# The memory attention's scores, transposes and values in other turns of the prompt attention

## The edit

Block 0's scores go from turn 9 to turn 8. Block 1's transposes go from turn 13 to turn 14 and its values from turn 14 to turn 15. In turn 14 TensorE makes the scores of the last piece (piece 19) before it transposes piece 15, and not after. ScalarE's copy of the gated memory outputs, which needs both blocks, goes from turn 15 to turn 16.

```diff
-PHASES = {0: (None, 0), 1: (None, 1), 5: (None, 2), 9: (0, 3), 10: (0, 4), 11: (0, 5), 12: (1, 3), 13: (1, 4), 14: (1, 5)}
+PHASES = {0: (None, 0), 1: (None, 1), 5: (None, 2), 8: (0, 3), 10: (0, 4), 11: (0, 5), 12: (1, 3), 14: (1, 4), 15: (1, 5)}
+PRODUCT_FIRST = 14
...
                 if x == FILLED - 1:
                     out.high_weights(act, 1)
+                if x == FILLED:
                     act.wait_ge(mem_ok, 2)
                     act.copy(out.mem_h[:, :, :], cat[:, HEADS:, :]).then_inc(out.mem_hi_ok, 1)
...
                 values(x)
+                if x == PRODUCT_FIRST:
+                    for y in UPCOMING[x]:
+                        product(y)
                 if x + 1 < len(SLOT):
                     turn(x + 1)
...
-                for y in UPCOMING[x]:
-                    product(y)
+                if x != PRODUCT_FIRST:
+                    for y in UPCOMING[x]:
+                        product(y)
                 u, p = PHASES.get(x, (None, None))
                 if u is not None:
                     of_block(u, p)
```

## The program it belongs to

```python
def blk(args):                       # mla_prompt, per block of queries
    ql, qp, i = args
    s = jnp.einsum('bqhc,bkc->bhqk', ql, ckv) + jnp.einsum('bqhr,bkr->bhqk', qp, kpe)
    ...
    p = jax.nn.softmax(s, axis=-1).astype(ckv.dtype)
    return jnp.einsum('bhqk,bkc->bqhc', p, ckv)

def mem_attend(q, mk, mv):
    s = jnp.einsum('bthd,bmhd->bhtm', q, mk).astype(jnp.float32) * MEM_SCALE
    p = jax.nn.softmax(s, axis=-1).astype(mv.dtype)
    return jnp.einsum('bhtm,bmhd->bthd', p, mv).reshape(B, T, MEM_W)

cat = jnp.concatenate([ret, mla, mem_o], axis=-1) * jax.nn.silu(gate)
return h + cat @ w_out
```

## Where the time went without the edit

| | |
|---|---|
| time, median of 3 runs | 651.87 us (648.88 to 726.08) |
| the profiled execution's own time | 650.76 us |
| its span, the slowest core (core 4) | 649.0 us (636.0 to 649.0 over the cores) |
| TensorE matmul (PE) busy | 606.7 us, 93% |
| VectorE (DVE) busy | 334.0 us, 51% |
| ScalarE (ACT) busy | 221.8 us, 34% |
| GpSimd (POOL) busy | 188.5 us, 29% |
| attention stage on core 4 | from about 491 us to the end |

### Profiler output for the unedited kernel

The page is one execution under the profiler, slowest core; times in us unless marked ns, Lnnn a source line. Parts: engine busy times, 40 slices in busy tenths (PEclk is TensorE's granted clock), DMA queues, the critical chain, the costliest instruction groups (busy, mean ns, idle before and its releaser), DMA issues. The chain is left out here.

```text
span 649.0 us, 12443 instructions; the slowest of 8 cores (636.0 to 649.0 us)
## 1 busy us (share of the span) xinstructions
PE 606.7 (93%) x5039; PEld 503.2 (78%) x5039; DVE 334.0 (51%) x674; ACT 221.8 (34%) x453; POOL 188.5 (29%) x236
## 2 busy tenths in 40 slices
PE   2998989999999999999999999999977899998994
PEld 2998979668878787878788778887864688887882
DVE  3657458936445356544454455446225323432595
ACT  5335546233323222332233123223213533426432
POOL 1048120214144234241444242423015342004101
PEclk9999989999999999999999999999986989999998
DMA  7989937693345253435453533350049940015301
GB/s 215 282 241 297 263 130 221 177 278 116 98 166 179 94 178 113 134 111 179 167 178 96 175 96 132 135 178 20 23 106 277 300 173 1 1 34 194 98 1 65
DMA packets 41202, 96.03 MB, mean 148 GB/s; under 512 B 6966, under 2 KB 23096, under 8 KB 38842
## 3 DMA queue, kind: packets, MB, share of 16 engines
q1 hardware_dynamic: 37562, 74.27, 37.4%
q0 software_dynamic: 3584, 20.97, 9.4%
HBM read 85.25 MB, written 9.98 MB: 147 GB/s over the span
## 5 line engine op out<-in xcount | busy, mean ns | idle before, releaser
L191 PE MATMUL first_ps<-kv_high,first_xh 128*128 128x512 f32 (+1 forms) x192 | 73.9, 385 | 0.0
L191 PE MATMUL first_ps<-kv_high,kv_xh 128*128 128x512 f32 (+1 forms) x192 | 72.4, 377 | 0.0
L192 PE MATMUL first_ps<-kv_low,first_xh 128*128 128x512 f32 (+1 forms) x192 | 71.6, 373 | 0.0
L193 PE MATMUL first_ps<-kv_high,first_xl 128*128 128x512 f32 (+1 forms) x192 | 71.5, 372 | 0.0
L192 PE MATMUL first_ps<-kv_low,kv_xh 128*128 128x512 f32 (+1 forms) x192 | 70.3, 366 | 0.0
L193 PE MATMUL first_ps<-kv_high,kv_xl 128*128 128x512 f32 (+1 forms) x192 | 70.3, 366 | 0.0
L191 PE MATMUL first_ps<-op_xh,op_wh 128*128 128x258 f32 x184 | 56.7, 308 | 11.6 <-DVE op_wl L403 11.5
L192 PE MATMUL first_ps<-op_xl,op_wh 128*128 128x258 f32 x184 | 53.0, 288 | 0.0
L193 PE MATMUL first_ps<-op_xh,op_wl 128*128 128x258 f32 x184 | 52.9, 287 | 0.0
L403 DVE TENSOR_TENSOR op_wl<-raw,op_wh 128x1024 fp32r<-128x1024 f32 x23 | 30.6, 1332 | 33.1 <-ACT op_wh L330 33.0
L1076 ACT ACTIVATE kv_v<-first_ps,kv_of_block 128x512 f32<-128x512 f32 x16 | 11.0, 688 | 101.3 <-PE first_ps L193 101.3
(11 more groups left out here) (359 smaller groups left out, 1341.9 us busy)
## 6 DMA issues: line engine op xcount, KB each, us to landing
raw<-w_tiles SPq DMA_DIRECT2D x23, 512.0 KB, 6.7
first_rows<-x_rows SPq DMA_DIRECT2D x16, 512.0 KB
out_w<-w_out SPq DMA_DIRECT2D x12, 512.0 KB, 7.6
first_xr<-x_t SPq DMA_DIRECT2D x8, 512.0 KB, 5.2
kv_xr<-x_t SPq DMA_DIRECT2D x8, 512.0 KB, 5.7
late_keys<-s_keys SPq DMA_DIRECT2D x8, 384.0 KB, 7.7
kv_rot<-rot_all SPq DMA_DIRECT2D x16, 144.0 KB, 3.4
mid_w_mem_keys<-w_mem SPq DMA_DIRECT2D x4, 512.0 KB, 8.5
```

Source lines behind the costliest of these rows:

```text
L191: pe.matmul(out, high_w, high_x, start=start, stop=False)
L192: pe.matmul(out, high_w, low_x, start=False, stop=False)
L193: return pe.matmul(out, low_w, high_x, start=False, stop=stop)
```

## On the chip

The edit cost 0.74% of the run time.

| | before | after |
|---|---|---|
| median, all runs | 652.21 us (8 runs) | 655.57 us (8 runs) |
| ratio of the times, after to before | | 1.0074, 95% interval 1.0053 to 1.0096 |
| profiled execution | 650.76 us | 655.06 us |
| span, slowest core | 649.0 us (core 4) | 653.3 us (core 2) |
| TensorE (PE) busy, share of that span | 606.7 us, 93% | 605.8 us, 93% |

A forecast was written before the change was run, and what follows sets the result against it. The prediction took TensorE to bound the kernel, except for short waits on the two softmaxes. 3.5 us lost at block 0 less 0.9 won at block 1 gave 2.6 us lost: 654 us, from 650 to 659.

The forecast's parts named there:

- VectorE held, the exponential late: Block 0's softmax holds VectorE ahead of the last piece's mask; transposes needing the exponential go at 565.8, not 561.60: 4.2 us added.
- Block 0's loss of 3.5 us: Block 0's scores in turn 8: 4.2 us added by the late exponential, the old 0.71 us wait hidden; about 3.5 us lost.
- a lower clock: TensorE's clock after the longer wait: could fall and add one or two us, beyond the 2.6 us sum.
- Block 1's gain of 0.9 us: Block 1: piece 19's scores and the transposes almost exchange places; its values cover turn 16's 0.7 us copy wait; 0.9 us won.
- The strongest way to the other side: VectorE reaches the range's last mask in time, all four waits vanish, about 648.5 us; faster by over 2% got 0.01.
- the four waits that were to vanish: TensorE's waits in these turns, 0.71, 0.92, 1.16 and 0.68 us, all gone if VectorE reaches the last mask in time.

## Looking back

### Why the prediction was right, and where its sum was short

The prediction was a small loss: 654 us, from 650 to 659. The kernel took 655.57 us. The direction and the mechanism held; the sum, 2.6 us lost, was too small. The traces show 3.4 to 3.6 us lost on every core between the end of piece 13's scores, in turn 8, and the first product behind the 20 turns, and the times 4.8 us (ratio 1.0074, 1.0053 to 1.0096).

- **The main cause.** Moving block 0's scores and softmax one turn earlier puts a wait of VectorE for ScalarE (2.00 us), the scaling of the probabilities (1.23 us) and the sample's output part (1.28 us) ahead of the mask of the range's last piece. TensorE then waits 2.83 us for the exponential that needs that mask. With that move alone the kernel took 1.0055 of the time before (1.0029 to 1.0081) and that stretch 53.3 to 53.6 us in place of 48.8. With all of the change, and the mask alone put ahead of the end of the softmax in VectorE's list, the wait was gone and the kernel took 0.9989 (0.9955 to 1.0022).
- **VectorE held, the exponential late.** Forecast: the transposes that need the exponential go 4.2 us later. From the end of piece 13's scores, in turn 8, they came after 10.67 us (549.44 to 560.11), before after 6.69 us (554.91 to 561.60): 3.98 us later. This term was right within 0.2 us.
- **Block 0's loss of 3.5 us: the term that was mis-sized.** It measured 4.6 to 4.8 us. Missing was what comes behind the wait: TensorE went on at its lower clock, 0.61 granted on the mean of 4.1 us on core 4, so that the step from piece 11's transposes to block 0's took 4.01 us where 2.69 us of work stood before (3.40 less the wait of 0.71). The prediction named a lower clock as one or two us that could come on top, and left it out of the sum; here it was 1.3 to 1.5 us, on all 8 cores. With useless matmuls in the wait the clock stayed at 1.00, and the part of the stretch up to block 0's transposes was 13.3 us in place of 14.7 (10.1 before the change).
- **Block 1's gain of 0.9 us.** In the trace of the kernel after it was 1.1 to 1.2 us on all cores, by the exchange as forecast: the last scores (1.15 us) now run ahead of the exponential of range 6 and the block's transposes behind it, and the wait of 0.68 us in turn 16 is gone. The waits of 0.92 and 1.16 us ahead of it became one of 2.10. But the gain is not safe. The longer wait stands at the edge of a second loss of clock: with block 0 back in turn 9 the same wait of 2.10 us left 3 cores at 47.7 us and sent 5 to 51 us, and the kernel took 0.9998 of the time before (0.9972 to 1.0025). With that wait filled by useless matmuls all 8 cores took 47.7 us, and the ratio was 0.9984 (0.9962 to 1.0006).
- **The strongest way to the other side**, 648.5 us if VectorE came to the mask in time. With the mask put ahead of the end of the softmax it did come in time, and the kernel took 0.9989 of the time before. Two of the four waits that were to vanish had others in their place: 0.73 us for ScalarE's copy of piece 10, behind block 0's exponentials in ScalarE's own list, and the wait of turn 14, now 2.10 us.
- **Open.** The stretch explains 3.5 of the 4.8 us, which lies at the lower edge of the interval. With both waits filled it explains 2.0 of 3.8 us (ratio 1.0058, 1.0036 to 1.0079), and there the mean span of the 8 cores grew by 2.4 us (1.7 to 3.1), so most of the rest lies with the slowest core alone. Cores that lose the clock in turn 14 in other executions may be a part of it (none did in the profiled one, 3 of 8 did with only the first wait filled). Another difference between cores lies ahead of the stretch, where both kernels do the same work: on 3 of 8 cores before and on 6 of 8 after, values, transposes and scores of an early turn ran slowly (granted clock 0.60 from 524 to 528 us on core 4 before), and from the first turn's transposes to the end of piece 13's scores these cores took 50.7 us, the others 49.1. How the rest is made up of these isn't shown.

### What to carry to other kernels

A table that moves a phase by one turn moves it in every engine's list; follow each list, and look for a wait on another engine that comes to stand ahead of something the critical engine needs. A two-step chain (reduce, wait for another engine, scale) is better split, with the urgent work between the halves: here that took back 4.2 of 4.6 us. And price a longer wait of TensorE with what follows it: 2.83 us idle cost another 1.3 to 1.5 us of slow matmuls.

### What the runs showed of the hardware

**The clock after a wait.** In turn 14 of the kernel before, a wait of TensorE of 1.16 us left the clock alone on all 8 cores. Behind 0.73 and 2.83 us, with the values of one piece between them, it fell on all 8 cores, and so it did with block 0's move alone. Behind 2.10 us in turn 14 it fell on none of 8 cores in the kernel after, on 5 with block 0 back, on 1 with the mask ahead and on 3 with the first wait filled, though the work around the wait was the same. In an early turn, which the change leaves as it was, it fell on 3 of 8 cores before and on 6 of 8 after. It fell to the lower of two levels: matmuls of 512 columns came every 0.42 us and not every 0.23. By the Trainium skill, "TensorE: Matmul & The Clock Gate" (What's actually happening), the gate that follows the engine's activity passes only the two levels of 1.2 and 2.4 GHz; the pace of the matmuls agrees. By the same section of the Trainium skill, the window in which that activity is watched runs free of the kernel's start; that this is why the same wait fares differently from core to core, no run here shows.

**Two subtractions that block each other.** On the cores that lost the clock in turn 14, another 1.5 to 1.7 us went to a wait for VectorE. Timeline of VectorE on core 0 of the kernel with block 0 back in turn 9:

```profile
589.10 1.22 DVE L1604 TENSOR_TENSOR out_wl<-out_w,out_wh 128x1024 fp32r<-128x1024 f32 x1
```

Timeline of GpSimd on the same core:

```profile
586.45 2.40 POOL L1799 TENSOR_TENSOR out_ret_l<-keep_cat_ret,out_ret_h 128x1024 fp32r<-128x1024 f32 x1 [24.02 <-ACT out_ret_h L1896]
589.10 3.46 POOL L1604 TENSOR_TENSOR out_wl<-out_w,out_wh 128x1024 fp32r<-128x1024 f32 x1 [0.26 <-ACT out_wh L1600]
```

Timeline of VectorE on core 3:

```profile
596.67 2.87 DVE L1604 TENSOR_TENSOR out_wl<-out_w,out_wh 128x1024 fp32r<-128x1024 f32 x1
```

Timeline of GpSimd on core 3:

```profile
596.06 2.40 POOL L1604 TENSOR_TENSOR out_wl<-out_w,out_wh 128x1024 fp32r<-128x1024 f32 x1 [0.26 <-ACT out_wh L1600]
```

The same subtraction takes VectorE 1.22 us and GpSimd 2.40 us where neither is held up. On core 0 both start at 589.10: VectorE takes its 1.22 us and GpSimd 3.46, nearly 1.22 + 2.40. On core 3 GpSimd started 0.61 us ahead and took 2.40 us, and VectorE took 2.87: it ended at 599.54, 1.08 us after GpSimd's end at 598.46. By the Trainium skill, "SBUF — State Buffer" (SBUF: two separate sides), a GpSimd operation that reads SBUF and a VectorE operation with two SBUF inputs share a port pair as an exclusive lock, which the first to start holds for its whole instruction. By that rule the second would take its own time after the first one's end; the traces agree within 0.2 us (1.08 for 1.22 on core 3, 2.24 for 2.40 on core 0). So a shift of 1.7 us in TensorE's work changed which of the two came first, and that put VectorE's result, on which the output projection waits, 1.65 us later (2.87 less 1.22).
